# A convolution's taps summed in pairs of 256 columns on GpSimd, with one more tap a chunk on ScalarE and one less on VectorE

**Trace summary.** The page is one execution under the profiler, slowest core; times in us unless marked ns, Lnnn a source line. Parts: engine busy times, 40 slices in busy tenths (PEclk is TensorE's granted clock), DMA queues, the critical chain, the costliest instruction groups (busy, mean ns, idle before and its releaser), DMA issues. The chain is left out here.

```text
span 609.0 us, 12547 instructions; the slowest of 8 cores (604.1 to 609.0 us)
## 1 busy us (share of the span) xinstructions
PE 590.4 (97%) x4762; PEld 551.6 (91%) x4762; DVE 381.8 (63%) x955; ACT 267.6 (44%) x689; POOL 203.6 (33%) x231
## 2 busy tenths in 40 slices
PE   7999999999999999999999999998999989998888
PEld 6599899899999999989989989998889989987887
DVE  3858694595496397387478478462554155999433
ACT  5743243335326316305315424337551345888541
POOL 3328325327316325335324425100000021798020
PEclk9999999999999999999999999999999999999989
DMA  8866108008107206404504503545578957776571
GB/s 255 280 167 181 37 12 235 33 0 225 55 1 199 79 0 164 115 1 139 141 0 118 160 2 87 156 122 157 180 206 251 307 181 211 245 216 207 176 231 34
DMA packets 24875, 84.74 MB, mean 139 GB/s; under 512 B 3056, under 2 KB 4848, under 8 KB 24688
## 3 DMA queue, kind: packets, MB, share of 16 engines
q1 hardware_dynamic: 24816, 83.94, 47.4%
HBM read 83.41 MB, written 0.52 MB: 138 GB/s over the span
## 5 line engine op out<-in xcount | busy, mean ns | idle before, releaser
L148 PE MATMUL all_bank_p<-layer_h_hi,all_w_hi 128*128 128x336 f32 (+2 forms) x488 | 167.4, 343 | 1.2 <-DVE layer_h_lo L1127 1.0
L150 PE MATMUL all_bank_p<-layer_h_hi,all_w_lo 128*128 128x336 f32 (+2 forms) x488 | 161.2, 330 | 0.0
L149 PE MATMUL all_bank_p<-layer_h_lo,all_w_hi 128*128 128x336 f32 (+2 forms) x488 | 161.1, 330 | 0.0
L196 POOL TENSOR_TENSOR all_w_lo<-all_w_raw,all_w_hi 128x1024 fp32r<-128x1024 f32 x38 | 90.6, 2385 | 131.1 <-ACT all_w_hi L190 131.1
L148 PEld LDWEIGHTS all_bank_p<-layer_h_hi,all_w_hi 128*128 128x128 f32 x488 | 91.6, 188 | 10.4 <-issue 4.6
L150 PEld LDWEIGHTS all_bank_p<-layer_h_hi,all_w_lo 128*128 128x128 f32 x488 | 91.6, 188 | 5.8
L149 PEld LDWEIGHTS all_bank_p<-layer_h_lo,all_w_hi 128*128 128x128 f32 x488 | 91.7, 188 | 4.8
L830 ACT ACTIVATE at_x_or_values_and_prob<-at_x_or_values_and_prob,at_bias 128x520 f32<-128x520 f32 x32 | 23.4, 730 | 132.8 <-DVE at_bias L1083 132.8
L1018 DVE TENSOR_TENSOR at_rope_parts_or_mixed<-all_bank_p,all_sin 64x160 f32<-64x160 f32 (+3 forms) x120 | 70.2, 585 | 1.6
L959 POOL TENSOR_TENSOR at_keys<-at_rope_parts_or_mixed 128x512 f32<-128x512 f32 (+1 forms) x32 | 34.8, 1097 | 72.6 <-DVE at_rope_parts_or_mixed L1018 72.6
L1015 DVE TENSOR_TENSOR at_rope_parts_or_mixed<-all_bank_p,all_cos 128x512 f32<-128x512 f32 (+2 forms) x38 | 27.9, 735 | 44.3 <-PE all_bank_p L150 38.6
(11 more groups left out here) (274 smaller groups left out, 1074.9 us busy)
## 6 DMA issues: line engine op xcount, KB each, us to landing
all_w_raw<-w SPq DMA_DIRECT2D x136, 512.0 KB, 5.5
all_w_raw<-xt SPq DMA_DIRECT2D x8, 512.0 KB, 4.2
at_x_or_values_and_prob<-xk SPq DMA_DIRECT2D x5, 512.0 KB, 9.8
ta_pp_weights<-pw SPq DMA_DIRECT2D x1, 1024.0 KB, 6.3
all_h_queries<-xq SPq DMA_DIRECT2D x1, 640.0 KB, 10.6
all_cos<-xk SPq DMA_DIRECT2D x1, 512.0 KB, 13.2
all_sin<-xk SPq DMA_DIRECT2D x1, 512.0 KB, 13.8
at_deep_prob<-xk SPq DMA_DIRECT2D x1, 512.0 KB, 15.2
```

The source lines that it names most:

```text
L148: pe.matmul(out, lhs[0], rhs[0], start=first, stop=False)
L149: pe.matmul(out, lhs[0], rhs[1], start=False, stop=False)
L150: return pe.matmul(out, lhs[1], rhs[0], start=False, stop=last)
L196: eng.tensor_tensor(self.lo[n % NW][:], self.raw[SPLIT[n] % NRAW][:], f(self.hi[n % NW][:]), ALU.subtract).then_inc(self.s_lo, 1)
```

**Starting point.**

| what | value |
|---|---|
| runs before | 610.30 and 692.83 us, median 651.57 us |
| profiled execution | 610.85 us, span 609.0 us (core 2) |
| spans of the 8 cores | 604.1 to 609.0 us |
| busy share TensorE / VectorE / ScalarE / GpSimd | 97% / 63% / 44% / 33% |
| convolution stretch | first u at 517.6 us, last join at 563.4 us |

**Task.**

```python
...
def _conv_branch(h, w_in, dw_w, dw_b, ln_g, ln_b, w_out):
    proj = h @ w_in.astype(h.dtype)
    a, b, z = jnp.split(proj, 3, axis=-1)
    u = a * jax.nn.sigmoid(b)
    u = lax.conv_general_dilated(
        u, dw_w.astype(u.dtype)[:, None, :],
        window_strides=(1,), padding=((CONV_WIDTH - 1, 0),),
        dimension_numbers=('NWC', 'WIO', 'NWC'),
        feature_group_count=CONV_CH) + dw_b.astype(u.dtype)
    u = jax.nn.silu(_layernorm(u, ln_g, ln_b))
    return (u * jax.nn.silu(z)) @ w_out.astype(h.dtype)
...
def reference(x, p, positions, pre_norm_g, post_norm_g, attn_w_in, attn_w_out,
              conv_w_in, conv_dw_w, conv_dw_b, conv_ln_g, conv_ln_b, conv_w_out,
              ple_w_proj, ple_w_gate):
    cos, sin = _rope_tables(positions)
    for i in range(DEPTH):
        h = _rmsnorm(x, pre_norm_g[i])
        j = i // N_MIXERS
        if i % N_MIXERS == 0:
            y = _attention_branch(h, attn_w_in[j], attn_w_out[j], cos, sin)
        else:
            y = _conv_branch(h, conv_w_in[j], conv_dw_w[j], conv_dw_b[j],
                             conv_ln_g[j], conv_ln_b[j], conv_w_out[j])
        x = x + _rmsnorm(y, post_norm_g[i])
        x = x + (p[i].astype(x.dtype) @ ple_w_proj[i].astype(x.dtype)) * \
            jax.nn.sigmoid(x @ ple_w_gate[i].astype(x.dtype))
    return x
```

**Change tried.** ScalarE makes 14 taps of every chunk (before 13, and 10 in the last), VectorE 17 (before 18, and 21 in the last). The two sums of a chunk now lie side by side in one buffer of 256 columns, and so do two successive taps, in a ring of three such buffers. GpSimd waits for two taps and adds both with one instruction of 256 columns, each add waiting for the one before; it makes six of them a chunk in place of eleven of 128 columns (eight in the last), and then folds the halves together as before.

```diff
--- before.py
+++ after.py
@@ -1225,7 +1225,7 @@
 
 
 
-NA = [13] * (KC - 1) + [10]
+NA = [14] * KC
 ND = [TAPS - n for n in NA]
 NRING = 4
 
@@ -1257,8 +1257,8 @@
         sig = [m.sb(f"conv_sigmoid{i}", [P, NQ]) for i in range(2)]
         zsl = m.sb("silu_z", [P, KC, OWN])
         u = [m.sb(f"u{i}", [P, NQ]) for i in range(2)]
-        acc = [[m.sb(f"acc{i}{j}", [P, OWN]) for j in range(2)] for i in range(2)]
-        tap = [m.sb(f"tap{i}", [P, OWN]) for i in range(4)]
+        acc = [m.sb(f"acc{i}", [P, 2 * OWN]) for i in range(2)]
+        tap = [m.sb(f"taps{i}", [P, 2 * OWN]) for i in range(3)]
         cv = m.sb("cv", [P, KC, OWN])
         cvsq = m.sb("cv_squares", [P, KC, OWN])
         result = m.sb("result", [P, KC, OWN])
@@ -1347,17 +1347,17 @@
             return output_bank(keep, c) if l == 0 else bank("out", 1, c)[:, 0:OWN]
 
 
-        act_taps = [(c, n) for c in range(KC) for n in range(2, NA[c])]
-        tap_index = {tap_of: g for g, tap_of in enumerate(act_taps)}
-        first_tap = [tap_index[c, 2] for c in range(KC)] + [len(act_taps)]
-
-        def tap_added(g):
-
-            return g + 1 + act_taps[g][0]
+        act_pairs = [(c, n) for c in range(KC) for n in range(2, NA[c], 2)]
+        pair_index = {pair: g for g, pair in enumerate(act_pairs)}
+        first_pair = [pair_index[c, 2] for c in range(KC)] + [len(act_pairs)]
+
+        def pair_added(g):
+
+            return g + 1 + act_pairs[g][0]
 
         def chunk_added(c):
 
-            return first_tap[c + 1] + c + 1
+            return first_pair[c + 1] + c + 1
 
         def dve_taps(c):
 
@@ -1550,10 +1550,15 @@
                     act.wait_ge(s_u, c + 1)
                     wait(act, s_cv, c - 1)
                     for n in range(NA[c]):
-                        g = tap_index.get((c, n), 0)
-                        if n >= 2 and g >= len(tap):
-                            act.wait_ge(s_padd, tap_added(g - len(tap)))
-                        act.activation((acc[q][n] if n < 2 else tap[g % len(tap)])[:], u[q][:, 2 + n:2 + n + OWN], ACT.Copy,
+                        half = slice(n % 2 * OWN, (n % 2 + 1) * OWN)
+                        if n < 2:
+                            to = acc[q]
+                        else:
+                            g = pair_index[c, n - n % 2]
+                            to = tap[g % len(tap)]
+                            if g >= len(tap) and n % 2 == 0:
+                                act.wait_ge(s_padd, pair_added(g - len(tap)))
+                        act.activation(to[:, half], u[q][:, 2 + n:2 + n + OWN], ACT.Copy,
                                        scale=chan[:, DWW + n, c:c + 1]).then_inc(s_acc0 if n < 2 else s_atap, 1)
 
                 def z_silu(c):
@@ -1647,14 +1652,14 @@
 
                     sums = acc[c % 2]
                     pool.wait_ge(s_acc0, 2 * (c + 1))
-                    for n in range(2, NA[c]):
-                        g = tap_index[c, n]
-                        pool.wait_ge(s_atap, g + 1)
+                    for n in range(2, NA[c], 2):
+                        g = pair_index[c, n]
+                        pool.wait_ge(s_atap, 2 * (g + 1))
                         if n >= 4:
-                            pool.wait_ge(s_padd, tap_added(g - 2))
-                        pool.tensor_tensor(sums[n % 2][:], sums[n % 2][:], tap[g % len(tap)][:], ALU.add).then_inc(s_padd, 1)
+                            pool.wait_ge(s_padd, pair_added(g - 1))
+                        pool.tensor_tensor(sums[:], sums[:], tap[g % len(tap)][:], ALU.add).then_inc(s_padd, 1)
                     pool.wait_ge(s_padd, chunk_added(c) - 1)
-                    pool.tensor_tensor(sums[0][:], sums[0][:], sums[1][:], ALU.add).then_inc(s_padd, 1)
+                    pool.tensor_tensor(sums[:, 0:OWN], sums[:, 0:OWN], sums[:, OWN:], ALU.add).then_inc(s_padd, 1)
                 for c in range(1, KC - 1):
                     pool.wait_ge(s_sq[1], c + 1)
                     wait(pool, s_yadd, c - 1)
@@ -1730,7 +1735,7 @@
                     dve.wait_ge(*product("a", 1, c))
                     dve.wait_ge(s_csig, c + 1)
                     if c >= 2:
-                        dve.wait_ge(s_atap, first_tap[c - 1])
+                        dve.wait_ge(s_atap, 2 * first_pair[c - 1])
                     if c == 0:
                         dve.wait_ge(s_scaled, 2)
                     dve.tensor_tensor(u[q][:], u[0][:] if c == 0 else bank("a", 1, c)[:, 0:NQ], sig[q][:], ALU.mult).then_inc(s_u, 1)
@@ -1739,7 +1744,7 @@
 
                     dve.wait_ge(s_dtap, dve_taps(c))
                     dve.wait_ge(s_padd, chunk_added(c))
-                    dve.tensor_tensor(cv[:, c, :], dacc[c % 2][0], acc[c % 2][0][:], ALU.add).then_inc(s_join, 1)
+                    dve.tensor_tensor(cv[:, c, :], dacc[c % 2][0], acc[c % 2][:, 0:OWN], ALU.add).then_inc(s_join, 1)
 
                 def joined(c):
```

**Estimate beforehand.** GpSimd was to pace the chunks, and the last join the kernel's end: a last chunk 0.4 us earlier, plus 1.4 us of taps and 0.5 us of GpSimd tail, about 1.5 us later, gave 612.0 us, range 608.8 to 615.5.

**Outcome.** Run time went up by 0.9%.

| kernel | median us | ratio to the kernel before |
|---|---|---|
| before | 611.86 (10 runs) | |
| after | 616.68 (11 runs) | 1.009, 95% interval 1.0066 to 1.0114 |

The changed kernel takes about 5.5 us more (0.009 x 612). The ratio compares the means without one slow execution of each kernel (692.83 and 644.19 us, one die at a lower clock); the medians are of all runs. The profiled execution after took 620.43 us, its span is 618.6 us on core 6.

A forecast was written before the change was run, and what follows sets the result against it.

The forecast's parts named there:

- An add of 256 columns lasts about 0.73 us: GpSimd's wide add in the convolution: about 0.73 us, by a straight line between 457 ns at 128 columns and 800 at 288.
- A pair costs 0.81 us with the wait for the one before: GpSimd's pairs, all into one sum: a 0.73 us add plus an estimated 0.08 us wait between dependent adds, 0.81 us.
- GpSimd paces the chunks at 5.35 us, 0.1 us better than before: Convolution chunks: six pairs and the fold take about 5.35 us on GpSimd, against 5.46 us before; only 0.1 us is left.
- Chunk 0 adds 0.6 us: VectorE's wait in chunk 1 for GpSimd's sum of chunk 0, 1.22 us before, grows by about 0.6 us.
- The last chunk starts 0.4 us earlier: Start of the convolution's last chunk: about 0.4 us earlier than before the change.
- its faster case: A 256-column add of only 0.6 us: VectorE's 5.2 us paces chunks, the last starts 1.5 us earlier, end about 609.5 us.
- The last chunk itself grows by 1.9 us (1.4 for ScalarE's taps, 0.5 for GpSimd's tail): Last chunk: ScalarE's taps grow from 10 to 14, by 1.4 us; GpSimd's tail (a pair and the fold) by 0.5 us.
- Behind the last join nothing changes: Kernel end: follows the last chunk directly, its join releasing the mean, the centring and all behind; no added time was counted there.

**Why the prediction was wrong.**

The main cause of the measured outcome (ratio 1.009, about 5.5 us) is that GpSimd, with more taps to add and each pair add waiting for the one before, became the engine that VectorE waits for, in the middle and above all in the last chunk. The convolution stretch, from the first u (the gated input of the taps) to the last join (VectorE adding its own sums to GpSimd's), grew from 46.08 to 50.05 us. Letting GpSimd alternate between two pair sums, with the same number and size of adds, took 2.82 us of that back; giving ScalarE 10 taps of the last chunk again in place of 14 took 1.74 us back; both together took 4.17 us back, and the kernel ran at 0.999 of the time before (0.9961 to 1.0019).

The prediction had the direction and the new pacemaker, GpSimd, but said 612.0 us, 1.5 us up, with a range to 615.5 us; the median was 616.68 us. Three of its steps failed: the price of a chained pair (0.81 us said, 0.872 measured), the start of the last chunk (0.4 us earlier said, 1.7 us later measured), and what follows the last join, which it took as unchanged and where the clock fell on five of eight cores. Its steps in turn:

- **An add of 256 columns lasts about 0.73 us: right.** It was read off a straight line between 457 ns at 128 and 800 ns at 288 columns; measured 728 ns. From 128 to 256 columns that is (728 - 457) / 128 = 2.1 ns a column. The Trainium skill's "GPSIMD Engine Reference", section 2.1 (Instruction dispatch), gives about 2.5 cycles an element for two inputs; at the 1.2 GHz that its section 3.1 reckons with, my estimate is 2.1 ns a column, and the trace agrees.
- **A pair costs 0.81 us with the wait for the one before: mis-sized, and the step that failed first.** I had taken 0.08 us, the gap between the last add and the fold. Six chained adds took 5.08 us, 0.872 us apart: the gap is 0.144 us. Those adds wait for the taps as well as for the add before, the fold only for an add; that this second wait is the difference is argued and was not tried. With two sums in turn the same adds came 0.69 us apart. The Trainium skill's "GPSIMD Engine Reference", section 2.1, also says that an instruction's completion gates what waits on its semaphore, and does not hold back the next GpSimd instruction; the trace agrees with both halves, 0.872 us apart for chained adds of 0.728 us and 0.69 us for alternating ones.
- **GpSimd paces the chunks at 5.35 us, 0.1 us better than before: the pacemaker right, the size wrong.** Six pairs of 0.87 us and the fold gave 5.59 us, 0.13 us worse than the 5.46 us before. The slip is 0.06 us for each of the five spacings between six pairs, 0.3 us; the prediction's sum, on the other side, held about 0.08 us too much for the last pair and the fold (the add that joins the two halves), so that it ended only 0.24 us too low. The five middle chunks took 27.87 us, not under 27.3.
- **Chunk 0 adds 0.6 us: too little.** From ScalarE's first tap to the join of chunk 0 it went from 6.35 us (526.21 - 519.86) to 7.41 us (529.85 - 522.44), by 1.06 us. 0.3 us of it is a longer gap ahead of the sixth pair add (0.43 us in place of 0.14), on all eight cores, for which no run has the reason.
- **The last chunk starts 0.4 us earlier: wrong in sign.** By the two steps above the last u came 40.78 us after the first, against 39.10 us: 1.7 us later. This is the larger part of what the sum missed in the stretch, 2.1 of 2.5 us. The 0.4 us did not follow from the prediction's own terms either: 0.1 us gained in each of six chunks, less 0.6 us lost at chunk 0, is nothing. Nor did its faster case (an add of 0.6 us, 609.5 us): a start 1.5 us earlier and 1.4 us more of taps at the end leave the time about where it was. That case did not arise, as an add took 0.728 us.
- **The last chunk itself grows by 1.9 us (1.4 for ScalarE's taps, 0.5 for GpSimd's tail): nearly right.** It grew by 2.31 us, from 6.97 to 9.28. The rest is that ScalarE began its last taps 1.54 us behind the start of the last u, where it had been 1.14 us: it waited for pair buffers in chunk 6, so its table load came later. With six buffers in place of three this chunk took 8.52 us.
- **Behind the last join nothing changes: wrong on some cores.** TensorE's wait for that join grew from 0.52 to about 2.8 us, and behind it cores 1, 2, 4, 5 and 6 of the profiled run had a granted clock of 0.50, 1.2 GHz, while cores 0, 3 and 7 kept 1.00, 2.4 GHz. The next product took 3.62 us on core 1 and 1.95 on core 3. Before and after the change some cores fall to 1.2 GHz once more, 26 to 29 us later; of the five, cores 1, 5 and 6 did so and needed 47.0 to 48.4 us to the end, cores 2 and 4 did not and needed 45.4 to 45.5, where all needed 43.8 to 45.3 us before. The time is that of the slowest core, so this counts. With matmuls put into the wait no core's clock fell there. The Trainium skill's "TensorE: Matmul & The Clock Gate", Part 1, tells of the two levels and that idleness brings the lower one; the trace agrees on five cores, while on three the same wait brought no fall.

The stretch explains 4.0 of about 5.5 us. The clock is shown to cost about 1.5 to 3 us on the cores that it meets behind the last join. Over the runs that the ratios compare the mean granted clock of the eight cores was 0.9954 after the change and 0.9966 in 22 runs of the kernel before, which I estimate at 0.7 us a core (0.0012 x 612); it was 0.9944 with single adds and the new split, where the wait was 3.0 us, and 0.9971 with two pair sums and ten last taps, where it was 0.8 us. So the clock is a part of the rest; that it is all of it is not shown, as the interval of the ratio (4.0 to 7.0 us) is too wide, and the first u starts 2 to 8 us apart among the cores of a profiled run, which moves the slowest core's time too.

The change could not have paid as it stood even without the pairs. With the split alone, and single adds to two sums in turn, GpSimd needed 5.49 us a chunk, the stretch took 49.19 us, and the time was 1.0079 of that before. The tap taken from VectorE was worth having only once GpSimd had room: with two pair sums the chunks came 5.25 us apart. Even then, with ten last taps, the stretch was only 0.2 us shorter than before, and the time the same. Before the change GpSimd idled only 0.32 us in a middle chunk and VectorE not at all; a tap moved between such engines moves the limit with it.

**What to carry to other kernels.**

When small adds are fused into larger ones, count the independent sums too: one sum in place of two made six adds of 0.73 us take 0.87 us each, and two wide sums gave the gain back with the same work. Look at the last chunk by itself: what is balanced in the middle need not be at the end, where a table load stands ahead of the taps and the next stage waits for the last result. And look at what an engine that merely waits does next: behind a wait of TensorE that grew from 0.5 to 2.8 us, some cores lost up to 3 us more to a lower clock.

**What the runs showed of the hardware.**

- On GpSimd, adds that alternate between two sums start slightly before the one ahead has ended by the profile (0.413 us apart at 0.457 us each, 0.69 us apart at 0.728 us), while an add that needs the one before starts 0.08 us (the fold) or 0.144 us (a pair, which waits for the taps too) behind its end. The second figure was not expected.
- TensorE's clock fell to 1.2 GHz behind a wait of 2.8 us for the last join on five of eight cores and stayed at 2.4 GHz on three after a wait of the same length. With six pair buffers, after 2.03 to 2.08 us, it fell on five of eight (the product took 3.30 to 3.45 us); with two pair sums, after 2.13 to 2.17 us, on one; with single adds and the new split, after 3.0 us, on six. After waits of 0.5, 0.8 and 1.1 us (the kernel before, two pair sums with ten last taps, one pair sum with ten last taps) it fell on none of eight each.
- Behind a wait of 1.87 us, 26 to 29 us later, it fell on four of eight cores in the kernel before and on five after the change: the matmuls there took 5.4 to 5.7 us in place of 4.09, and such a core took 1.4 us more to the end.
